# A hybrid decoder block on eight cores: another start of the weight stream, a longer warm-up, and the first expert tiles moved forward

## The chip, the cores and the metric

The program runs on all eight cores of one Trainium2 chip. The cores form two dies, cores 0 to 3 and cores 4 to 7. No core waits for another: each computes 64 of the 512 tokens and writes its own output. The metric is the device time in microseconds of the slowest core, taken as the median of several runs.

## The reference, cut to what matters

```
h = rms_norm(x)
q, k, v, g_ret, u_val, u_gate, gate_a, gate_b = split(h @ w_in)
a = retention_branch(q, k, v, g_ret)         # chunkwise retention, group norm, projection
b = conv_branch(u_val, u_gate)               # 31-tap causal depthwise conv, layer norm, projection
x = x + (sigmoid(gate_a) * a + sigmoid(gate_b) * b) @ w_out
hn = rms_norm(x)
x = x + peer_ffn(hn)                         # experts, below
return rms_norm(x)

# peer_ffn, for each of 512 tokens and 8 heads
scores = (hn @ w_query) . sub_keys           # two sets of 128 keys per head
16 best of each set -> 16 best sums          # expert = e1 * 128 + e2, of 16384
gates = softmax(best)
out = sum over 128 experts of gelu(hn . u_tab[e]) * gate * v_tab[e]
```

`x` is 512 x 1024 in float32, all weights are float32. Each token reads 128 rows of `u_tab` and 128 rows of `v_tab`, 1024 numbers each.

## The kernel before, in words

**Two parts.** The first part (the mixers) streams 34 blocks of weights of 1 MB each from memory through a ring of buffers, `wslot`. The 34 loads are issued by SyncE (line 344) in a fixed order; a load whose buffer is still in use waits for the projection that reads it last. The second part (the experts) takes the 64 tokens x 128 experts in 64 tiles of 128 rows. For each tile GpSimd issues an indirect DMA (line 817) that gathers 128 rows of a joined table (`u` and `v` side by side, 8 KB a row, 1 MB a tile) into one of eight buffers `rows`. TensorE broadcasts the tokens' `hn` to the 128 rows of the tile (job `BC`, `spread_rows`, line 631, into PSUM), VectorE multiplies the `u` half by it and sums it to 128 dot products (line 1150), ScalarE applies the gelu (line 764), VectorE multiplies by the gates (`weigh`, line 1141), and TensorE adds the `v` half, weighted, to an accumulator in PSUM bank 3 (`V`, `add_rows`, line 640). Only when `add_rows(g)` is done may GpSimd issue the gather of tile g + 8. The accumulator is opened by one matmul that copies the residual `x1` in (line 644).

**Orders.** Each engine runs one program written out by hand. TensorE's is listed once more as `JOBS` (lines 98 to 119): a job's number is the value of `pe_done` at which its result can be read, and the list also hands out the PSUM banks. So whatever moves in TensorE's program moves in `JOBS`.

**The start.** SyncE loads, in this order: the 128 x 128 identity (64 KB, line 349, a part of `consts`), the last 128 of the 512 rows of `x` (512 KB, tile 3 of `xr`), the small parameters `prm`, weight loads 0 and 1, the rest of `consts`, weight load 2, the rotary table, the other three tiles of `x`, and then weight loads 3 and on. Load 0 is the query weights (job `Q`), loads 1 and 2 are `UV`, 3 and 4 are `UG`, 5 is `K`. TensorE warms up with `WARM[0]` = 4 matmuls on zeros (line 449), transposes tile 3 of `x` (line 443, eight transposes, which need the identity), warms up with `WARM[1]` = 4 more, and waits for load 0 and for VectorE's copy of the transposes. Then come `Q` (line 399), a broadcast of the row norms (`RB`), `UV`, the transposes of the other three tiles, the rotary tables (`CS`), `UG`, `K` (line 479) and the rest. An fp32 matmul is two records in the trace, so four warm-up matmuls are eight records.

**From the mixers to the experts.** A "stage" is two of the eight heads; there are four. For stage s TensorE projects the queries (`QT{s}`, two parts, line 411), transposes them (`QX`), and multiplies with the keys (`PS`, line 613). VectorE ranks (`rank_first`, `pick`, `rank_second`, `pick`) and TensorE moves the chosen expert numbers across partitions (`across(u)`, job `TI`, line 586) so that `take_experts(u)` on VectorE can write the indices that GpSimd's gathers read, eight tiles for each u. `gates(s)`, `gates_across(s)` (job `TG`) and `take_gates(s)` do the same for the gates. TensorE runs stages 0, 1 and 2 first, then `gates_across(0)`, the parameter broadcast `spread_param(1)` (job `RW` 1, line 511), the residual (line 644), and only then the first `BC`. VectorE does all of stage 0 (with `take_experts(1)`, `gates(0)` and `take_gates(0)` in this order) before the first dot product.

Of the kernel before, what the change touches and what calls it, by code (L numbers as in the profile page):

```python
# [91 lines left out]
Z_SLOTS = 8  # L92
WARM = (4, 4)
SINGLES = 4
# [8 lines left out]
JOBS += [("HT", 0), ("HT", 1), ("QT0", 0), ("MS", 0), ("QT0", 1), ("QX", 0), ("PS", 0)]  # L103
for _s in range(1, STAGES - 1):
    JOBS += [(f"QT{_s}", 0), (f"QT{_s}", 1), ("TI", _s - 1), ("QX", _s), ("PS", _s)]
JOBS += [("TG", 0), ("RW", 1)]

# [3 lines left out]
TAKE_AT = {1: 4, 2: 9, 3: 16}  # L111
ROWS_AT = [list(batch) for batch in BATCHES[:-SINGLES]] + [[TILES - SINGLES, TILES - SINGLES + 1]] + [[g] for g in range(TILES - SINGLES + 2, TILES)] + [[], []]
for _k in range(len(BATCHES) + 1):
    JOBS += [("BC", g) for g in ROWS_AT[_k]]
    JOBS += [("V", g) for g in (BATCHES[_k - 1] if _k else ())]
    for _s in range(1, STAGES):
        JOBS += [("TI", SUBS * _s), ("TI", SUBS * _s + 1), ("TG", _s)] if TAKE_AT[_s] == _k else []
    JOBS += [(f"QT{STAGES - 1}", 0), (f"QT{STAGES - 1}", 1), ("QX", STAGES - 1), ("PS", STAGES - 1)] if _k == SCORE_AT else []
# [43 lines left out]
def build(nc, xw, weights, table, keys, consts, params, rowp, rope, out):  # L162
# [135 lines left out]
    bank_free = [sem(f"bank_free{i}") for i in range(8)]  # L298
    ident_in, cst_in, prm_in, rope_in, rowp_in, key_in = (sem(f"{n}_in") for n in ("ident", "cst", "prm", "rope", "rowp", "key"))
    x_in = [sem(f"x_in{i}") for i in range(WT)]  # L300
    w_in = [sem(f"w_in{i}") for i in range(len(SLOT_KB))]
    row_in = [sem(f"row_in{i}") for i in range(G_SLOTS)]
# [37 lines left out]
    def _(sp):  # L340
# [7 lines left out]

        sp.dma_start(ident, consts[:, 0:P]).then_inc(ident_in, 16)
        load_x(WT - 1)  # L350
        sp.dma_start(prm[:, :], params).then_inc(prm_in, 16)
        for i in range(2):
            load(i)
        sp.dma_start(cst[:, P:], consts[:, P:]).then_inc(cst_in, 16)
        load(2)
# [19 lines left out]
    def _(pe):  # L375
# [13 lines left out]
        def columns(job, parts, rhs, n):  # L389

            b = start((job, 0))
            for part in range(parts):
                load = FIRST_LOAD[job] + part
                weights_in(load)
                for j in range(2):
                    t = 2 * part + j
                    w = w_slot(load, 2)[:, j, :].rearrange("p (c m) -> p c m", c=DC)
                    for c in range(DC):
                        mm = pe.matmul(b[:, t * n:(t + 1) * n], w[:, c, :], rhs[:, c, :], start=(c == 0), stop=(c == DC - 1))  # L399
                end(mm)  # L400
# [36 lines left out]
        def window(tt):  # L437
            pe.wait_ge(x_in[tt], 16)
            for part in range(2):
                b = start(("XT", 2 * tt + part))  # L440
                for q in range(4):
                    c = 4 * part + q
                    mm = pe.transpose(b[:, q * P:(q + 1) * P], xr[:, tt, c * P:(c + 1) * P], ident)
                end(mm)
# [8 lines left out]

        pe.wait_ge(ident_in, 16)
        window(WT - 1)
# [139 lines left out]

        def score(s):

            for part in range(2):
                if s == 0:
                    pe.wait_ge(hnT_done, part + 1)  # L600
                if (s, part) == (0, 1):
                    row_sum(0, sq1_done, ss1)
                project_part(f"QT{s}", lambda c: hnT[:, c // 2, c % 2, :], DC, 2, 2 * P, part)
            if s in (1, 2):
                across(s - 1)
            pe.wait_ge(qrow_done, s + 1)
# [27 lines left out]
        def add_rows(g):  # L634
# [7 lines left out]
            end(mm)  # L642

        pe.matmul(psum[:, ACC, :], ident, x1[:, :], start=True, stop=False)
        for k in range(len(BATCHES) + 1):
            for g in ROWS_AT[k]:
                spread_rows(g)
            if k:
                for g in BATCHES[k - 1]:
                    if g >= TILES - 2:  # L650
                        pe.wait_ge(last_v_in[g - TILES + 2], 16)
                    pe.wait_ge(weigh_done, k)
                    add_rows(g)
            for s in range(1, STAGES):
                if TAKE_AT[s] == k:
# [3 lines left out]
            if k == SCORE_AT:  # L659
                score(STAGES - 1)  # L660
        row_sum(1, sqf_done, ssf)

    @block.scalar
    def _(act):
# [90 lines left out]
        for s in range(STAGES - 1):  # L755
            if s == 2:
                exp(0)
            scores_out(s)
        param_out(1)
        for k, batch in enumerate(BATCHES):  # L760
            if k == SCORE_AT:
                scores_out(STAGES - 1)
            act.wait_ge(dot_done, batch.stop)
            act.activation(ge[:, batch.start:batch.stop], dots[:, batch.start:batch.stop], ACT.Gelu).then_inc(gelu_done, 1)  # L764
            for s in RANK_AT:
                if RANK_AT[s] == k - 1:
                    exp(s)
# [14 lines left out]
    def _(pool):  # L782
        steps = [0]

        def step(ins):
            ins.then_inc(pool_step, 1)
            steps[0] += 1
            return steps[0]

        pool.memset(wide_w[:, :, :, :], 0.0).then_inc(zero_done, 1)  # L790
        pool.memset(mean512[:, :], 1.0 / (CH * P)).then_inc(pair_done, 1)
        pool.wait_ge(ident_in, 16)
        for half in range(2):
# [37 lines left out]
    def _(dve):  # L831
# [39 lines left out]
        inverse_square(slice(WT - 1, WT))  # L871
        dve.wait_ge(ident_in, 16)
        dve.wait_ge(rt3_done, 1)
# [253 lines left out]
        pick(0, 1)  # L1127
        take_experts(1)
        gates(0)
        take_gates(0)  # L1130

# [12 lines left out]
        for k, batch in enumerate(BATCHES):  # L1144
            for g in batch:
                u = rows[:, g % G_SLOTS, 0, :]
                dve.wait_ge(row_in[g % G_SLOTS], 16 * (g // G_SLOTS + 1))
                done(dve, ("BC", g))
                b = BANK["BC", g][0]
                dve.scalar_tensor_tensor(u, u, 1.0, psum[:, b:b + 2, :].rearrange("p b d -> p (b d)"), ALU.mult, ALU.mult,  # L1150
                                         accum_out=dots[:, g:g + 1]).then_inc(dot_done, 1)
                free(("BC", g), dot_done, g + 1)
            weigh(k)
# [35 lines left out]
def constants():  # L1189
# [3 lines left out]
    parts = {  # L1193
        "ident": np.eye(P), "hmask": (p[:, None] // HALF == np.arange(H)[None, :]),
        "qdecay": decays(np.arange(T)) / 8.0, "causal": (p[:, None] <= np.arange(T)[None, :] + P - T),
# [4 lines left out]
    }  # L1200
    return np.concatenate([parts[name] for name, _ in CONSTS], axis=1).astype(np.float32)

# [77 lines left out]
```

## Time and profile before

| | |
|---|---|
| time, median of 3 runs | 338.11 us (337.42 to 338.22) |
| time of the profiled execution | 339.21 us |
| span of its slowest core (core 1), first to last instruction | 337.3 us |
| what lies around the span | 1.9 us |
| spans of the other cores | 331.5 to 336.9 us |
| bytes moved by DMA, per core | 106.95 MB, mean 317 GB/s |
| of these: gathers, and all loads of the other queue | 67.11 MB and 39.42 MB |
| busy: TensorE, VectorE, ScalarE, GpSimd | 79%, 55%, 16%, 22% |

The table is of core 1. Spans start with a core's first instruction; "granted clock" is the share of full speed that TensorE's clock had, 0.5 being the lower of its two levels (1.2 GHz) and 1.0 the higher (2.4 GHz). A share of 1 for DMA means that all 16 DMA engines of the core were busy.

### The profile page before, as it was taken

Reading aid. Unit: us, or ns where it says so; the run is one execution under the profiler, and the core shown is the slowest. Engines: PE = TensorE matmul, PEld = TensorE weight load, DVE = VectorE, ACT = ScalarE, POOL = GpSimd, SP = SyncE. Lnnn points to the kernel's source line nnn. Section 1 sums busy time; section 2 is a strip of 40 time slices with the busy share of each in tenths; the row PEclk is TensorE's granted clock in tenths of the full one; section 3 lists DMA queues with packets and bytes.
Section 4 is the critical chain, followed back from the end, with each engine's and each line's share of the span. In section 5 each row is a group of like instructions: output and inputs, shape, how many; then the busy total and the mean of one; then the engine's idle time right before and its main releaser. Section 6 shows DMA issues by size and latency. Waiting matters only on the chain.

```text
span 337.3 us, 4633 instructions; the slowest of 8 cores (331.5 to 337.3 us)
## 1 busy us (share of the span) xinstructions
PE 267.4 (79%) x1614; PEld 131.3 (39%) x1614; DVE 184.1 (55%) x719; ACT 55.6 (16%) x112; POOL 74.5 (22%) x96
## 2 busy tenths in 40 slices
PE   7799999999999864685698589758776767658672
PEld 5798744689445443331234114212221121112110
DVE  2025399990411374169875887788544344344453
ACT  4042004014411412213001300030000000000003
POOL 1000036000030026004233225522242422423300
PEclk9679999999999999559789979996787877987799
DMA  7999999999999938997999999999999999999992
GB/s 183 318 344 343 330 354 337 356 349 332 325 313 329 341 119 279 299 372 243 328 329 334 351 331 327 336 337 348 336 344 315 344 338 341 340 341 326 349 336 84
DMA packets 15922, 106.95 MB, mean 317 GB/s; under 512 B 1782, under 2 KB 2422, under 8 KB 3484
## 3 DMA queue, kind: packets, MB, share of 16 engines
q0 software_dynamic: 9504, 67.11, 58.4%
q1 hardware_dynamic: 6252, 39.42, 34.8%
q8 instruction: 13, 0.21, 0.2%
q14 instruction: 9, 0.07, 0.1%
q10 hardware_dynamic: 144, 0.13, 0.1%
HBM read 106.40 MB, written 0.26 MB: 316 GB/s over the span
## 4 chain that ended last, share of the span: by engine, by line
PE 47%; DMA 28%; DVE 15%; issue 3%; another core or an unknown queue 2%; ACT 2%; POOL 1%; POOLq 0%; SPq 0%; DVEq 0%; ACTq 0%
DMA rows<-table,idx 21%; PE psum L411 8%; PE psum L640 7%; DVE rows L1150 7%; PE psum L399 7%; DMA rows<-table,last_idx 5%; PE psum L505 4%; PE psum L479 4%; PE psum L631 3%; PE psum L426 3%; DVE picked L1088 3%; DMA wslot<-weights 2%; PE psum L532 1%; PE psum L494 1%
## 5 line engine op out<-in xcount | busy, mean ns | idle before, releaser
L1150 DVE SCALAR_TENSOR_TENSOR rows<-rows,psum 128x1024 f32<-128x1024 f32 x64 | 78.1, 1221 | 56.6 <-DMA rows<-table,idx 42.4
L817 POOL DMA_INDIRECT rows<-table,idx x62 | 58.3, 940 | 151.9 <-PE psum L640 118.7
L631 PE MATMUL psum<-hsplit,sel 64*128 64x512 f32 x256 | 53.4, 509 | 47.2 <-DVEq L845 46.2
L640 PE MATMUL psum<-rows,wide_w 128*32 128x512 f32 x512 | 80.2, 753 | 1.9 <-DMA rows<-table,last_idx 1.9
L631 PEld LDWEIGHTS psum<-hsplit,sel 64*128 64x128 f32 x256 | 23.0, 217 | 92.7 <-DVEq L845 80.1
L640 PEld LDWEIGHTS psum<-rows,wide_w 128*32 128x32 f32 x512 | 15.2, 127 | 44.6 <-issue 31.7
L764 ACT ACTIVATE ge<-dots 128x2 f32<-128x2 f32 (+1 forms) x34 | 6.9, 203 | 154.8 <-DVE rows L1150 154.7
L915 DVE SCALAR_TENSOR_TENSOR cacc<-cpad,prm,cacc 128x64 f32<-128x64 f32 x120 | 30.2, 329 | 0.1
L399 PE MATMUL psum<-xT,wslot 128*128 128x96 f32 (+1 forms) x160 | 23.1, 317 | 2.3 <-DMA wslot<-weights 2.3
L399 PEld LDWEIGHTS psum<-xT,wslot 128*128 128x128 f32 x160 | 22.8, 232 | 3.4 <-issue 3.4
L411 PE MATMUL psum<-wslot,hT 128*64 128x512 f32 (+1 forms) x96 | 18.0, 524 | 0.0
L800 POOL TENSOR_TENSOR ktmp<-kraw,cs 128x512 f32<-128x512 f32 x4 | 5.3, 1358 | 46.8 <-ACT kraw L667 46.8
L411 PE MATMUL psum<-wslot,hnT 128*64 128x256 f32 x128 | 14.9, 381 | 0.1
L1141 DVE TENSOR_TENSOR wide_w<-ge,gm 128x16 f32<-128x16 f32 (+1 forms) x34 | 6.4, 187 | 14.6 <-ACT ge L764 13.6
L505 PE MATMUL psum<-scm,xr 128*128 128x256 f32 x64 | 14.0, 379 | 0.0
L479 PE MATMUL psum<-xT,wslot 128*128 128x512 f32 x32 | 13.9, 593 | 0.0
L505 PEld LDWEIGHTS psum<-scm,xr 128*128 128x128 f32 x64 | 12.2, 190 | 1.7
L1088 DVE SCALAR_TENSOR_TENSOR picked<-cst,pf,cande 128x20 bf16<-128x20 f32 (+1 forms) x64 | 12.0, 251 | 0.0
L411 PEld LDWEIGHTS psum<-wslot,hnT 128*64 128x64 f32 x128 | 9.7, 137 | 4.3 <-issue 0.8
L810 POOL CAST sel<-pair 128x64 fp32r<-128x64 f32 x16 | 2.9, 233 | 36.9 <-issue 36.9
L411 PEld LDWEIGHTS psum<-wslot,hT 128*64 128x64 f32 x96 | 6.7, 137 | 9.0 <-issue 7.7
L857 DVE TENSOR_TENSOR xT<-psum,prm 128x512 f32<-128x512 f32 x8 | 5.5, 692 | 6.2 <-DMA prm<-params 5.2
(177 smaller groups left out, 228.0 us busy)
## 6 DMA issues: line engine op xcount, KB each, us to landing
wslot<-weights SPq DMA_DIRECT2D x34, 1024.0 KB, 16.6
xr<-xw SPq DMA_DIRECT2D x4, 512.0 KB, 14.9
keyT<-keys SPq DMA_DIRECT2D x1, 1024.0 KB, 6.6
rows<-table,idx POOLq DMA_INDIRECT x62
cst<-consts SPq DMA_DIRECT2D x1, 173.0 KB, 10.7
thin_rope<-rope SPq DMA_DIRECT2D x1, 144.0 KB, 14.3
out<-x SPq DMA_DIRECT2D x1, 128.0 KB, 1.8
out<-x ACTq DMA_DIRECT2D x1, 128.0 KB, 2.0
```

The lines of the kernel that those rows point to most:

```text
L399: mm = pe.matmul(b[:, t * n:(t + 1) * n], w[:, c, :], rhs[:, c, :], start=(c == 0), stop=(c == DC - 1))
L411: mm = pe.matmul(b[half * T:(half + 1) * T, 0:n], lhs(c), w[:, q, half * n:(half + 1) * n], start=(c == 0), stop=(c == chunks - 1))
L426: mm = pe.matmul(b[half * T:(half + 1) * T, 0:2 * P], lhs(c), w[:, half * HD + piece * 2 * P:half * HD + (piece + 1) * 2 * P], start=(fres ...
L479: mm = pe.matmul(b, w[:, c, :], xT[:, c, :], start=(c == 0), stop=(c == DC - 1))
L505: mm = pe.matmul(b[:, j * H * T:(j + 1) * H * T], xr[:, mt, c * P:(c + 1) * P], scm[:, mt, :], start=(mt == 0), stop=(mt == WT - 1))
L631: mm = pe.matmul(psum[:, BANK["BC", g][half], :], sel[tok, g % NT, :], hsplit[tok, part, :], start=(part == 0), stop=(part == 1))
L640: mm = pe.matmul(psum[q * 32:(q + 1) * 32, ACC, :], wide_w[:, g % Z_SLOTS, th, NT - 1 - n:NT - 1 - n + T // 2], rows[:, slot, 1, half * HD ...
L764: act.activation(ge[:, batch.start:batch.stop], dots[:, batch.start:batch.stop], ACT.Gelu).then_inc(gelu_done, 1)
L817: pool.indirect_dma_start(rows[:, g % G_SLOTS, :, :].rearrange("p a d -> p (a d)"), None, table, bass.IndirectOffsetOnAxis(idx[:, g // SNT ...
L915: ins = dve.scalar_tensor_tensor(cacc[:, ch, :], src, PR("dww", ch * TAPS + k), cacc[:, ch, :], ALU.mult, ALU.add)
L1088: n_k = step(dve.scalar_tensor_tensor(picked[:, k, 0:n], C("iota")[:, 0:n], pf[:, s, k:k + 1], cande[:, s, 0:n], ALU.is_equal, ALU.mult, a ...
L1150: dve.scalar_tensor_tensor(u, u, 1.0, psum[:, b:b + 2, :].rearrange("p b d -> p (b d)"), ALU.mult, ALU.mult, accum_out=dots[:, g:g + 1]).t ...
```

## The change

Four things are changed.

1. Loads. Load 0, the query weights, is issued as two halves of 512 KB with a semaphore each, and TensorE waits for the second half only before the second half of `Q`. Tile 3 of `x` is loaded in two halves, the left by SyncE as its first DMA, the right by ScalarE on its own queue.
2. The identity is no longer loaded; GpSimd makes it with a memset and an `affine_select`.
3. The second warm-up has six matmuls in place of four.
4. Orders. TensorE issues `BC` 0, `BC` 1 and the residual matmul right after the scores of stage 1, ahead of stage 2. `gates_across(0)` comes before the scores of stage 2. `spread_param(1)` and ScalarE's `param_out(1)` go into the loop over the tiles (at k = 3). VectorE takes the first dot product right after `gates(0)`, and `take_experts(1)` and `take_gates(0)` come behind it.

```
-WARM = (4, 4)
+WARM = (4, 6)
...
-for _s in range(1, STAGES - 1):
-    JOBS += [(f"QT{_s}", 0), (f"QT{_s}", 1), ("TI", _s - 1), ("QX", _s), ("PS", _s)]
-JOBS += [("TG", 0), ("RW", 1)]
+JOBS += [("QT1", 0), ("QT1", 1), ("TI", 0), ("QX", 1), ("PS", 1), ("BC", 0), ("BC", 1)]
+JOBS += [("QT2", 0), ("TI", 1), ("QT2", 1), ("TG", 0), ("QX", 2), ("PS", 2)]
...
+ROWS_AT[0] = []
+FINAL_ROW_AT = 3
...
-        sp.dma_start(ident, consts[:, 0:P]).then_inc(ident_in, 16)
-        load_x(WT - 1)
+        sp.dma_start(xr[:, WT - 1, 0:HD], xw[SEQ - P:SEQ, 0:HD]).then_inc(x_in[WT - 1], 16)
         sp.dma_start(prm[:, :], params).then_inc(prm_in, 16)
-        for i in range(2):
-            load(i)
-        sp.dma_start(cst[:, P:], consts[:, P:]).then_inc(cst_in, 16)
+        sp.dma_start(wslot[0][:, 0:D], weights[0][:, 0:D]).then_inc(q_left_in, 16)
+        sp.dma_start(wslot[0][:, D:], weights[0][:, D:]).then_inc(w_in[0], 16)
+        load(1)
+        sp.dma_start(cst[:, P:], consts).then_inc(cst_in, 16)
...
-                weights_in(load)
+                if job == "Q":
+                    pe.wait_ge(q_left_in, 16)
+                else:
+                    weights_in(load)
                 for j in range(2):
+                    if job == "Q" and j == 1:
+                        weights_in(load)
...
+                if part == 1 and tt == WT - 1:
+                    pe.wait_ge(x_right_in, 16)
...
-        for s in range(STAGES - 1):
-            score(s)
-        gates_across(0)
-        spread_param(1)
-        pe.wait_ge(sel_done, 2 * TOKS)
-        pe.wait_ge(lo_done, 1)
-        pe.wait_ge(zero_done, 1)
...
+        query(0, 0)
+        row_sum(0, sq1_done, ss1)
+        query(0, 1)
+        match(0)
+        query(1, 0)
+        query(1, 1)
+        across(0)
+        match(1)
+        pe.wait_ge(sel_done, 2 * TOKS)
+        pe.wait_ge(lo_done, 1)
+        pe.wait_ge(zero_done, 1)
+        spread_rows(0)
+        spread_rows(1)
         pe.matmul(psum[:, ACC, :], ident, x1[:, :], start=True, stop=False)
+        query(2, 0)
+        across(1)
+        query(2, 1)
+        gates_across(0)
+        match(2)
...
+            if k == FINAL_ROW_AT:
+                spread_param(1)
...
+        act.dma_start(xr[:, WT - 1, HD:], xw[SEQ - P:SEQ, HD:]).then_inc(x_right_in, 16)
+        act.wait_ge(x_right_in, 16)
         squares(WT - 1)
...
-        param_out(1)
         for k, batch in enumerate(BATCHES):
...
+            if k == FINAL_ROW_AT:
+                param_out(1)
...
+        pool.memset(ident, 1.0).then_inc(ident_done, 1)
+        pool.wait_ge(ident_done, 1)
+        pool.affine_select(ident, ident, [[-1, P]], ALU.is_equal, 0.0, base=0, channel_multiplier=1).then_inc(ident_done, 1)
...
-        take_experts(1)
         gates(0)
-        take_gates(0)
...
             for g in batch:
...
+                dot(g)
+                if g == 0:
+                    take_experts(1)
+                    take_gates(0)
```

`query(s, part)` is one part of `QT{s}`, `match(s)` is `QX` and `PS` of stage s: together they are the old `score(s)`. `dot(g)` is the body that stood in VectorE's loop (lines 1146 to 1152).

## Rows read from the trace of the kernel before

**Rows 1.** Spans and mean granted clock of four of the eight cores
```profile
core 0: 333.2 us, clock 0.896
core 1: 337.3 us, clock 0.876
...
core 4: 336.7 us, clock 0.888
core 5: 332.0 us, clock 0.886
```

**Rows 2.** Stretches of core 1: length, busy us of engines, granted clock, DMA share, GB/s
```profile
12.00:20.00 8.00, 8.00 (x40) 8.00 (x39) 1.87 (x4) 0.38 (x1) 0.00 (x0) 0.50 0.99 320
121.00:128.00 7.00, 4.34 (x42) 3.13 (x40) 5.92 (x54) 2.02 (x4) 3.02 (x3) 1.00 0.12 16
152.50:155.50 3.00, 2.29 (x20) 0.89 (x24) 2.70 (x13) 1.49 (x2) 1.62 (x2) 1.00 0.29 63
170.00:318.00 148.00, 110.16 (x678) 35.49 (x670) 87.92 (x312) 11.89 (x34) 48.71 (x52) 0.83 0.99 338
```

**Rows 3.** The stretch 121 to 128 us of core 5, same columns
```profile
121.00:128.00 7.00, 5.96 (x42) 4.30 (x42) 5.10 (x44) 2.27 (x4) 5.61 (x6) 0.76 0.82 298
```

**Rows 4.** The stretch 121 to 128 us of core 2, same columns
```profile
121.00:128.00 7.00, 6.43 (x38) 4.35 (x38) 4.58 (x41) 2.27 (x4) 5.17 (x7) 0.55 0.92 343
```

**Rows 5.** TensorE of core 1 in order of time, 0 to 40 us
```profile
6.39 1.89 PE L449 MATMUL psum<-hs 128*128 128x256 f32 x8
10.55 6.17 PE L399 MATMUL psum<-xT,wslot 128*128 128x64 f32 x32 [2.27 <-DMA wslot<-weights]
...
38.27 1.91 PE L479 MATMUL psum<-xT,wslot 128*128 128x512 f32 x4
```

**Rows 6.** TensorE of core 0 in order of time, 0 to 45 us
```profile
10.73 3.75 PE L399 MATMUL psum<-xT,wslot 128*128 128x64 f32 x32 [1.54 <-DMA wslot<-weights]
...
19.02 3.81 PE L399 MATMUL psum<-xT,wslot 128*128 128x96 f32 x32 [0.71 <-DMA wslot<-weights]
...
34.51 10.92 PE L479 MATMUL psum<-xT,wslot 128*128 128x512 f32 x25
```

**Rows 7.** Core 1, DMA issues of short stretches before 4.2 us: KB, us to landing
```profile
xr<-xw SPq DMA_DIRECT2D x1, 512.0 KB, 4.2
...
wslot<-weights SPq DMA_DIRECT2D x1, 1024.0 KB, 8.3
prm<-params SPq DMA_DIRECT2D x1, 78.0 KB, 4.8
...
wslot<-weights SPq DMA_DIRECT2D x1, 1024.0 KB, 14.3
```

**Rows 8.** The page's costliest groups: GpSimd's largest elementwise work at the start
```profile
L800 POOL TENSOR_TENSOR ktmp<-kraw,cs 128x512 f32<-128x512 f32 x4 | 5.3, 1358 | 46.8 <-ACT kraw L667 46.8
```

**Rows 9.** Gathers issued by GpSimd, core 1: the first and the ninth
```profile
124.38 1.13 POOL L817 DMA_INDIRECT rows<-table,idx  x1 [26.24 <-DVE idx L1108]
...
152.25 0.94 POOL L817 DMA_INDIRECT rows<-table,idx  x1 [18.28 <-PE psum L640]
```

**Rows 10.** Gathers issued by GpSimd, core 5: the first and the ninth
```profile
120.79 1.13 POOL L817 DMA_INDIRECT rows<-table,idx  x1 [26.25 <-DVE idx L1108]
...
140.49 0.94 POOL L817 DMA_INDIRECT rows<-table,idx  x1 [10.11 <-PE psum L640]
```

**Rows 11.** Core 1 in order of time, from stage 2 to the first `V`
```profile
136.39 0.17 DVE L1108 CAST idx<-psum 128x8 uint32<-128x8 f32 x1 [5.79 <-remote]
...
140.19 2.07 PE L511 MATMUL psum<-thin_rows 6*128 6x512 f32 x2
...
142.19 2.08 PE L644 MATMUL psum<-x,cst 128*128 128x512 f32 x2
...
148.36 1.22 PE L631 MATMUL psum<-hsplit,sel 64*128 64x512 f32 x4 [0.23 <-DVEq L845]
...
149.51 2.87 PE L640 MATMUL psum<-rows,wide_w 128*32 128x512 f32 x16
```

More of the change, by code:

```diff
@@ L115 @@
     JOBS += [("V", g) for g in (BATCHES[_k - 1] if _k else ())]
+    JOBS += [("RW", 1)] if _k == FINAL_ROW_AT else []
     for _s in range(1, STAGES):
@@ L298, in build @@
     bank_free = [sem(f"bank_free{i}") for i in range(8)]
-    ident_in, cst_in, prm_in, rope_in, rowp_in, key_in = (sem(f"{n}_in") for n in ("ident", "cst", "prm", "rope", "rowp", "key"))
+    ident_done, cst_in, prm_in, rope_in, rowp_in, key_in = (sem(n) for n in ("ident_done", "cst_in", "prm_in", "rope_in", "rowp_in", "key_in"))
     x_in = [sem(f"x_in{i}") for i in range(WT)]
+    x_right_in, q_left_in = sem("x_right_in"), sem("q_left_in")
     w_in = [sem(f"w_in{i}") for i in range(len(SLOT_KB))]
@@ L452, in _ @@
         warm(WARM[0])
-        pe.wait_ge(ident_in, 16)
+        pe.wait_ge(ident_done, 2)
         window(WT - 1)
@@ L594, in gates_across, with query, match @@
             end(mm)
[L596 to L605, printed above, removed]
+        def query(s, part):
+            if s == 0:
+                pe.wait_ge(hnT_done, part + 1)
+            project_part(f"QT{s}", lambda c: hnT[:, c // 2, c % 2, :], DC, 2, 2 * P, part)
+        def match(s):
             pe.wait_ge(qrow_done, s + 1)
@@ L659, in _ @@
             if k == SCORE_AT:
-                score(STAGES - 1)
+                query(STAGES - 1, 0)
+                query(STAGES - 1, 1)
+                match(STAGES - 1)
         row_sum(1, sqf_done, ssf)
@@ L788, in step @@
             return steps[0]
+        pool.memset(ident, 1.0).then_inc(ident_done, 1)
+        pool.wait_ge(ident_done, 1)
+        pool.affine_select(ident, ident, [[-1, P]], ALU.is_equal, 0.0, base=0, channel_multiplier=1).then_inc(ident_done, 1)
         pool.memset(wide_w[:, :, :, :], 0.0).then_inc(zero_done, 1)
         pool.memset(mean512[:, :], 1.0 / (CH * P)).then_inc(pair_done, 1)
-        pool.wait_ge(ident_in, 16)
+        pool.wait_ge(ident_done, 2)
         for half in range(2):
@@ L871, in _ @@
         inverse_square(slice(WT - 1, WT))
-        dve.wait_ge(ident_in, 16)
+        dve.wait_ge(ident_done, 2)
         dve.wait_ge(rt3_done, 1)
@@ L1127, in _, with dot @@
         pick(0, 1)
-        take_experts(1)
         gates(0)
-        take_gates(0)
+        def dot(g):
+            u = rows[:, g % G_SLOTS, 0, :]
+            dve.wait_ge(row_in[g % G_SLOTS], 16 * (g // G_SLOTS + 1))
+            done(dve, ("BC", g))
+            b = BANK["BC", g][0]
+            dve.scalar_tensor_tensor(u, u, 1.0, psum[:, b:b + 2, :].rearrange("p b d -> p (b d)"), ALU.mult, ALU.mult,
+                                     accum_out=dots[:, g:g + 1]).then_inc(dot_done, 1)
+            free(("BC", g), dot_done, g + 1)
         def weigh(k):
@@ L1145, in _ @@
             for g in batch:
[L1146 to L1152, printed above, removed]
+                dot(g)
+                if g == 0:
+                    take_experts(1)
+                    take_gates(0)
             weigh(k)
@@ L1193, in constants @@
     parts = {
-        "ident": np.eye(P), "hmask": (p[:, None] // HALF == np.arange(H)[None, :]),
+        "hmask": (p[:, None] // HALF == np.arange(H)[None, :]),
         "qdecay": decays(np.arange(T)) / 8.0, "causal": (p[:, None] <= np.arange(T)[None, :] + P - T),
@@ L1200, in constants @@
     }
-    return np.concatenate([parts[name] for name, _ in CONSTS], axis=1).astype(np.float32)
+    return np.concatenate([parts[name] for name, _ in CONSTS[1:]], axis=1).astype(np.float32)
 def rotary_tables(core):
```

## The prediction

> **What bounds the kernel now.** I read the spans of the cores first, then the busy share of the DMA engines over the span, then stretches of single cores, and last the order of time at the start and between 120 and 155 us.
>
> The cores fall into two groups [rows 1]: 1, 3 and 4 need 336.7 to 337.3 us, the other five 331.5 to 333.6 (0 and 5 are shown, and 1 and 4 of the others). The time of the program is that of the slowest, so it is set by the first group.
>
> In the long stretch of the gathers core 1 moves 338 GB/s at a DMA share of 0.99 [rows 2]. So the end is set by the bytes, at about 337 GB/s, and by the time in which the engines have nothing to do. TensorE's 79% hides a second bound: in the first part its chain decides when the first gather is issued.
>
> Core 1 has two holes. In 121 to 128 us the DMA share is 0.12, so 7.0 x 0.88 = 6.2 us are lost; in 152.5 to 155.5 it is 0.29, so 3.0 x 0.71 = 2.1 us are lost [rows 2]. In core 5 the first stretch has 0.82, so 1.3 us are lost [rows 3], and the second hole isn't there. The difference, 4.9 and 2.1 us, covers the 5.3 us between the spans.
>
> The first hole opens when the last weights have landed and no gather is in flight. Core 1 issues its first gather at 124.38, core 5 at 120.79 [rows 9, 10]. The 3.6 us between them come from the start: in core 1 the granted clock is 0.50 from 12 to 20 us [rows 2], its `Q` takes 6.17 us where core 0's takes 3.75, and its `K` begins at 38.27 where core 0's begins at 34.51 [rows 5, 6]. Ahead of the fall TensorE sat 2.27 us waiting for load 0 in core 1 and 1.54 us in core 0, which did not fall [rows 5, 6]. The clocks of cores 3 and 4 fell too, after waits of the same kind. So the clock, and with it the time of the whole program, hangs on a wait of some 2 us between 8 and 11 us.
>
> The second hole opens because eight buffers are full and the ninth gather waits for the first `V`: it is issued at 152.25 in core 1 and at 140.49 in core 5 [rows 9, 10]. In core 1 VectorE and ScalarE sit 5.8 us for a release that the trace can't name, up to 136.39; then `RW` 1 and the residual take 2.07 and 2.08 us at the low clock, and the first `V` starts at 149.51 [rows 11]. The dies differ here: cores 0 to 3 all have the unnamed wait, and all four a hole of about 2 us near 150; cores 4 to 7 have neither.
>
> **The change part by part.**
>
> Identity on chip: a memset and a select over 128 x 128. The trace has no `affine_select`. From below it costs 0.2 us (the memset of such a tile); from above 1.36 us, the largest elementwise instruction there, of four times the elements [rows 8]. With the start at 0.7 us it is done by 1.1 to 2.5 us. It is first needed by the transposes, which wait for `x` anyhow (1.17 + 4.2 = 5.4 us [rows 7]). I take 0. The 64 KB less in the stream are 0.2 us at 337 GB/s, for every core.
>
> `x` in halves on two queues: the same bytes. One 64 KB load less stands ahead of them, and SyncE issues the first at 0.74 in place of 1.17, so the transposes start up to 0.5 us earlier. A loss is possible if the second queue only shares the engines: then the right half lands when the whole did, 0.
>
> Query weights in halves: load 0 landed at 2.11 + 8.3 = 10.4 us, `prm` at 1.64 + 4.8 = 6.4 us [rows 7]. So 1 MB took 4.0 us, and the left half should land 2.0 us before the whole, plus 0.4 for what is gone ahead of it: about 8.0 us, the right half at 10.0. Each half of `Q` takes 3.75 / 2 = 1.9 us [rows 6], so the right half is there when it is wanted.
>
> The longer warm-up: two matmuls more are 4 records at 1.89 / 8 us, 0.95 us, at the high clock [rows 5], and twice that at the low one. Before, the warm-up ended at 8.28 and the wait ran to 10.55. Now it begins at about 6.0, has 12 records (2.8 us), and ends at about 8.8, after the left half has landed. The wait that preceded the fall of the clock is gone: 0 us where 2.27 stood. If TensorE is at the low clock there, the warm-up lasts up to 5.7 us and ends at 11.7, 1.2 us after the old start of `Q`. The wait for load 2 (below) hides most of that.
>
> What is late next: load 2 lands at 3.52 + 14.3 = 17.8 us in core 1 [rows 7], and none of this moves it by more than 0.2. In core 0 `UV`'s second half already waited 0.71 us for it [rows 6]. `Q` 8.8 to 12.6, `UV`'s first half from load 1 (about 13.1) to 16.8, then 0.8 us of waiting. So TensorE has two short waits, of 0.5 and 0.8 us, where it had one of 2.27, and from there the stream of loads paces it up to `K`. That bounds the gain for a core whose clock never fell: `K` at 34.51 at present, and not more than about 1 us before that (0 to 1; I take 0.5). For a core whose clock fell the gain is 38.27 - 34.0 = 4.3 us (3.7 to 4.8).
>
> From `K` to the first gather TensorE has no wait for DMA in any core and the order is unchanged, so the first gather moves by as much: to about 120.1 in core 1, 120.3 in core 5. The first hole goes from 6.2 to about 0.9 us in cores 1, 3 and 4 (5.3 gained; 4.9 to 6.2), and from 1.3 to 0.9 in the others.
>
> The new orders. `across(0)` stays where it was, so no gather is issued later. `BC` 0 and 1 and the residual (1.22 + 1.22 + 2.08 = 4.5 us at the low clock [rows 11], half at the high one) move ahead of stage 2, and `RW` 1 goes into the loop. Behind them wait `QT2`, `across(1)` and the scores of stage 2. `across(1)` feeds gathers 8 to 15, which wait for `V` anyhow. VectorE's first dot waits for row tile 0 (some 6 us after issue, 126 us), about when `gates(0)` is done; behind it wait `take_experts(1)` and `take_gates(0)`, for 1.2 us, and these are needed only by `weigh(0)`. In core 1 the stretch from `RW` 1 to the first `V` was 149.5 - 140.2 = 9.3 us; left in it are `BC` 2 and 3, 2.4 us at most. 6.9 less the 4.5 (or 2.3) that moved ahead of stage 2 leaves 2.4 to 4.6 us; I take 4, since TensorE is at the high clock before stage 2. With the start's 4.3 the ninth gather comes at 152.25 - 4.3 - 4 = 144. Eight tiles of 1 MB are 8 x 3.1 = 25 us; begun at 122 they have landed at 147, and a gather needs some 3 us from issue to flow (124.38 to the end of the hole), so 144 is just in time. I take 1.6 of the 2.1 us (0.5 to 2.1) in cores 0 to 3, and 0 in cores 4 to 7. `RW` 1 in the loop costs 1 to 2 us of a TensorE that isn't the bound there: 0.
>
> **The sum**, per core. Core 1: 337.3 - 5.3 - 1.6 - 0.2 = 330.2. Core 4, without the second hole: 336.7 - 5.3 - 0.2 = 331.2. Core 5: 332.0 - 0.4 - 0.2 = 331.4. Core 0: 333.2 - 0.4 - 1.6 - 0.2 = 331.0. The slowest is then about 331.3, and with the 1.9 us around the span 333.2. The profiled execution was 1.1 us above the median of the runs, so the median should be 332.1.
>
> One rule speaks for a smaller start. The left half is 512 KB, and loads one behind the other go from landing to landing: load 0 in 4.0 us after `prm`, and loads 1 and 2 with the rest of `consts` in 7.4 us after load 0 [rows 7], which is 2.27 MB at 307 GB/s, without a visible fixed part. The Trainium skill (DMA: Bandwidth & Descriptors, section Bandwidth) advises DMAs of 1 MiB or more, and gives a fixed part of some 2 us to each. If that part weren't hidden by the queue, the right half would land at about 12 and `Q` end there at 14; by the landings shown here it doesn't, and the sum above goes by these.
>
> **The rivals.**
>
> (a) The clock still falls in some core. The start has shorter waits, but also two new ones, and where a core's clock falls differs from core to core by luck: 3 of 8 fell, after 1.8 to 2.3 us, none after 1.6 or less. Then that core keeps its 6.2 us hole, and the order alone helps it: 337.3 - 1.6 - 0.2 = 335.5 in cores 0 to 3, 336.5 in cores 4 to 7, so 336.3 to 337.3 as a median. Against it: the longest wait I get is 0.8 us.
>
> The Trainium skill (TensorE: Matmul & The Clock Gate, Part 1) says that the same kernel shows a different number of slow matmuls from run to run; the split of 3 to 5 among equal cores agrees. By that rule eight cores are eight chances, which is why (a) keeps 15 in 100.
>
> (b) The hole near 150 stays in cores 0 to 3, because the unnamed 5.8 us grow with the new order or fall ahead of the first dot. Then core 0 ends at 333.2 - 0.4 - 0.2 = 332.6, and the median is 333.4.
>
> (c) The rate falls, and the kernel is slower. Place: the gathers of all cores. If the memory behind several cores is the limit, holes in one are filled by the others. The gathers are 67.11 MB, 199 us at 337 GB/s, so 1% of rate is 2.0 us; the 6.0 us that I forecast are used up at 3.0% (327 GB/s), and beyond 3.5% the change is slower: at 4% 340. Against it: with core 3 in its hole, core 2 moved 343 GB/s, against core 1's 338 in the long stretch, 1.5% [rows 4, 2]. The Trainium skill (DMA: Bandwidth & Descriptors, section Bandwidth) puts the memory's limit at about 358 GB/s per core when both cores of a domain stream; 338 lies under it.
>
> (d) Nothing is gained at the start, because the stream of loads paces TensorE anyhow. For cores 0 and 5 this is so nearly true that I gave them 0.5 us. For 1, 3 and 4 it isn't: their `K` starts 3.8 us after that of the others.
>
> **How the numbers follow.** The forecast (no fall of the clock, holes closed as above) has 70 in 100: 330.3 to 333.3. (a) has 15, (b) 8, (c) 4, and 3 are left for no change at all. The range that leaves out no more than 2 in 10 takes in the forecast, (b) and the lower half of (a): 330.2 to 336.6. A measurement of this kernel tells 0.3%, 1 us, from no change. Faster than 337.1: the forecast, (b), and most of (a), 0.88. Same: the rest of (a) and the 3, 0.07. Slower: 0.05.
>
> **What would show it.** A granted clock of 1.0 from 12 to 20 us in all eight cores, `Q` starting at 8 to 9.5 us with a wait for the left half under 0.5 us, `K` at 33.5 to 34.6 in all cores; the first gather at about 120.2 in all; DMA share in 121 to 128 above 0.85 everywhere; the ninth gather at 136 to 145; spans of the eight cores within 2.5 us of each other. The prediction is wrong if a core still shows 0.50 early on, if the share in 121 to 128 us stays low with an early first gather (then loads, not TensorE, were late), or if the rate in the long stretch is below 330 GB/s.

## The result, and the profile after

The changed kernel takes 337.26 us (median of 20 runs, 335.23 to 338.65), the kernel before, run beside it, 339.4 (20 runs). The ratio is 0.995, with an interval of 0.9932 to 0.9967. It is faster by half a per cent, where 1.8% was forecast, and 337.26 us lies outside the range of 330.2 to 336.6. Of the 5.2 us between 337.26 and the forecast of 332.1, 1.3 are not the change's: the kernel before had shown 338.11 in the three runs that the prediction had, and 339.4 in twenty. In some executions the cores of one die ran over 1% longer at a lower clock than those of the other; the ratios and the medians of spans leave these out.

Spans and mean granted clock of all cores after, as in [rows 1]:

```profile
core 0: 331.9 us, clock 0.890
core 1: 335.6 us, clock 0.884
core 2: 332.3 us, clock 0.898
core 3: 336.7 us, clock 0.876
core 4: 333.7 us, clock 0.839
core 5: 330.8 us, clock 0.841
core 6: 333.7 us, clock 0.893
core 7: 331.2 us, clock 0.892
```

The slowest core is at 336.7, where it was at 337.3. The fastest is at 330.8, so the spread that was to shrink to 2.5 us is 5.9.

Stretches of core 3, the slowest (length, busy us of the engines, granted clock, DMA share, GB/s), against [rows 2]:

```profile
12.00:20.00 8.00, 6.27 (x33) 6.08 (x32) 1.88 (x4) 0.00 (x0) 0.00 (x0) 0.66 1.00 312
121.00:128.00 7.00, 4.34 (x23) 2.57 (x21) 5.99 (x53) 2.74 (x5) 3.96 (x5) 0.70 0.30 95
152.50:155.50 3.00, 3.00 (x18) 0.61 (x10) 2.97 (x19) 0.00 (x0) 1.22 (x2) 0.67 1.03 339
170.00:318.00 148.00, 104.75 (x628) 32.96 (x618) 82.94 (x290) 11.49 (x32) 44.91 (x48) 0.83 0.99 338
```

Read from the bottom. The rate is 338 GB/s, as before. The hole at 152.5 is gone: a DMA share of 1.03 where 0.29 stood. The hole at 121 is not: 0.30, so 4.9 us are lost in it. And at the top the granted clock is 0.66, so it still fell. Core 0, whose clock did not fall, loses 7.0 x 0.19 = 1.3 us in that stretch, as much as core 5 lost before [rows 3]:

```profile
121.00:128.00 7.00, 6.04 (x32) 3.50 (x34) 6.32 (x49) 2.27 (x4) 5.47 (x6) 0.76 0.81 301
```

Where it fell is in the order of time. TensorE of core 3 after, `Q`, then `UV`, then `K` (against [rows 5]):

```profile
8.70 3.85 PE L407 MATMUL psum<-xT,wslot 128*128 128x64 f32 x32 [0.51 <-DMA wslot<-weights]
...
14.55 10.61 PE L407 MATMUL psum<-xT,wslot 128*128 128x96 f32 x64 [1.73 <-DMA wslot<-weights]
...
36.85 3.63 PE L489 MATMUL psum<-xT,wslot 128*128 128x512 f32 x8
```

`Q` starts 1.9 us earlier than in core 1 before and runs at full clock. Then TensorE waits 1.73 us for load 1, the granted clock goes from 1.00 to 0.50 at about 14.5, and `K` starts at 36.85. The wait has moved from one side of `Q` to the other.

In core 1 after, the wait is still in front of `Q`:

```profile
5.74 2.76 PE L459 MATMUL psum<-hs 128*128 128x256 f32 x12
10.06 5.56 PE L407 MATMUL psum<-xT,wslot 128*128 128x64 f32 x32 [1.57 <-DMA wslot<-weights]
...
37.78 2.77 PE L489 MATMUL psum<-xT,wslot 128*128 128x512 f32 x6
```

The longer warm-up (12 records, 2.76 us) ended at 8.50, and the left half of the query weights landed at about 9.9. Core 0 after has two waits and no fall, and its `K` is where it was before (34.51, [rows 6]):

```profile
14.23 3.81 PE L407 MATMUL psum<-xT,wslot 128*128 128x96 f32 x32 [1.08 <-DMA wslot<-weights]
19.10 3.81 PE L407 MATMUL psum<-xT,wslot 128*128 128x96 f32 x32 [1.06 <-DMA wslot<-weights]
...
34.59 10.92 PE L489 MATMUL psum<-xT,wslot 128*128 128x512 f32 x25
```

The first and the ninth gather of core 3 after (GpSimd in order of time), against [rows 9]:

```profile
122.96 1.13 POOL L845 DMA_INDIRECT rows<-table,idx  x1 [26.24 <-DVE idx L1136]
...
140.90 0.94 POOL L845 DMA_INDIRECT rows<-table,idx  x1 [8.36 <-PE psum L640]
```

The ninth is issued 18 us after the first in place of 28, 11.3 us earlier than in core 1 before. From the start of `K` to the first gather every core before needed 86.1 us, and so did six of the eight after (the other two are cores 4 and 5, at 87.6 and 87.7; the last section says why). So a `K` that comes late makes the first gather late by as much.

### The profile page after: what moved, and what is told of

Same layout as the page of the kernel before. It is cut to its first block, busy times and chain, and to the rows that moved or that the text cites. A ratio compares the mean times of both kernels' runs of the same rounds, so it can differ in the third digit from the quotient of the medians.

```text
span 336.7 us, 4647 instructions; the slowest of 8 cores (330.8 to 336.7 us)
## 1 busy us (share of the span) xinstructions
PE 270.1 (80%) x1618; PEld 130.0 (39%) x1618; DVE 184.1 (55%) x719; ACT 55.6 (16%) x112; POOL 74.8 (22%) x98
## 4 chain that ended last, share of the span: by engine, by line
PE 44%; DMA 42%; DVE 7%; issue 2%; ACT 2%; POOL 1%; SPq 0%; DVEq 0%; POOLq 0%; ACTq 0%
DMA rows<-table,idx 33%; PE psum L419 10%; PE psum L640 6%; PE psum L407 5%; DMA rows<-table,last_idx 5%; PE psum L515 4%; PE psum L489 4%; DVE rows L1164 4%; DMA wslot<-weights 4%; PE psum L434 3%; PE psum L631 3%; POOL rows L845 1%; PE psum L542 1%; PE psum L504 1%; PE psum L621 1%
## 5 line engine op out<-in xcount | busy, mean ns | idle before, releaser
L640 PE MATMUL psum<-rows,wide_w 128*32 128x512 f32 x512 | 84.4, 790 | 3.3 <-DMA rows<-table,last_idx 2.1
L631 PEld LDWEIGHTS psum<-hsplit,sel 64*128 64x128 f32 x256 | 22.7, 214 | 93.1 <-DVEq L873 86.1
L640 PEld LDWEIGHTS psum<-rows,wide_w 128*32 128x32 f32 x512 | 15.9, 131 | 48.7 <-issue 34.0
L407 PE MATMUL psum<-xT,wslot 128*128 128x96 f32 (+1 forms) x160 | 21.8, 305 | 2.2 <-DMA wslot<-weights 2.2
L407 PEld LDWEIGHTS psum<-xT,wslot 128*128 128x128 f32 x160 | 21.4, 220 | 3.6 <-DMA wslot<-weights 1.9
L489 PEld LDWEIGHTS psum<-xT,wslot 128*128 128x128 f32 x32 | 6.0, 190 | 7.2 <-issue 7.2
```

The costliest lines, as they stand in the source:

```text
L489: mm = pe.matmul(b, w[:, c, :], xT[:, c, :], start=(c == 0), stop=(c == DC - 1))
L631: mm = pe.matmul(psum[:, BANK["BC", g][half], :], sel[tok, g % NT, :], hsplit[tok, part, :], start=(part == 0), stop=(part == 1))
L640: mm = pe.matmul(psum[q * 32:(q + 1) * 32, ACC, :], wide_w[:, g % Z_SLOTS, th, NT - 1 - n:NT - 1 - n + T // 2], rows[:, slot, 1, half * HD ...
```

## The experiments

Two theories stood against each other. **A**: all of the gain is that of the orders; the start gives nothing, because its waits only moved, and a core whose clock falls at the start sets the time. **B**: the gain is the start's. Rivals C, D and E are named in the expectations. The four chips were not alike, so each ratio is to the kernel before on the same chip. "Die 0" and "die 1" below are the median spans of cores 0 to 3 and 4 to 7 over the runs, "slowest" the median of the slowest core, "fell" the number of cores, in the one profile, whose clock was low before 25 us.

| run | warm-up, loads, orders | ratio (interval) | die 0 | die 1 | slowest | fell |
|---|---|---|---|---|---|---|
| before, beside 1 to 4 | 4, old, old | 1 | 335.3 | 333.1 | 337.0 | 3 (profile above) |
| 1 | 4, old, new | 0.9963 (0.9934 to 0.9992) | 333.0 | 332.4 | 335.9 | 1 |
| 2 | 6, new, old | 0.9975 (0.9953 to 0.9997) | 334.6 | 333.1 | 336.3 | 3 |
| 3 | 10, new, new | 0.9913 (0.9882 to 0.9945) | 332.6 | 333.0 | 334.4 | 0 |
| 4 | 9, old, new | 0.9936 (0.9909 to 0.9963) | 332.9 | 333.0 | 335.1 | 0 |
| before, beside 5 to 8 | 4, old, old | 1 | 334.3 | 332.1 | 336.6 | |
| 5, the changed kernel | 6, new, new | 0.9946 (0.992 to 0.9971) | 331.8 | 331.1 | 334.6 | 3 |
| 6 | 10, new, new | 0.9909 (0.9874 to 0.9943) | 331.2 | 331.4 | 333.6 | 0 |
| 7 | 6 and 4 more, new, new | 0.9941 (0.991 to 0.9973) | 331.6 | 332.2 | 334.6 | 1 |
| 8 | 0, new, new | one run, 337.57 us | | | 335.7 | 8 |

**Run 1, the orders alone.** The new orders on the old start (identity loaded, whole query weights, `WARM = (4, 4)`).

> The order edits alone, on the old start (identity loaded, whole query weights, 4 warm-up matmuls). Theory A (the gain of the change is that of the orders, which close the hole near 150 us in cores 0 to 3, and the start gives nothing because its waits only moved): ratio 0.994 to 0.996, in the profile no hole near 150 us, first gather at 124 to 125 us in cores whose clock fell at the start. Rival B (the gain is that of the start): ratio 1.000, within 0.002.

Ratio 0.9963. The hole near 150 us is gone in all eight cores. In the one core whose clock fell, the first gather is at 125.0. Die 0 gains 2.3 us, die 1 0.7. The ratio is at the edge of what theory A expected, and rival B's 1.000 lies just outside the interval. The start is that of the kernel before, where three cores fell; here it is one. So the number of cores in a single profile is no measure of a start, and is added up over profiles below.

**Run 2, the start alone.** The new loads and `WARM = (4, 6)`, the old orders.

> The start edits alone (identity on chip, halves, 6 warm-up matmuls), old orders. Theory A: ratio 0.998 to 1.001; still two to four cores whose granted clock is 0.50 at 11 to 20 us, after a wait for load 1 between Q and UV of 1.5 us or more or for the left half ahead of Q; the hole near 150 us is back. Rival B: ratio 0.995, with the hole near 150 us.

Ratio 0.9975: less than the orders, and just clear of 1. Three cores fell: core 1 after 2.07 us of waiting ahead of `Q`, core 3 after 0.34 and 0.49 around it and 1.41 for load 1, and core 6 after only 0.83 and 0.18. The ninth gather is at 146 to 152 us again in cores 0 to 3. The two ratios multiply to 0.9938, the change is at 0.995 and 0.9946: two small gains that add within their intervals. B falls; A had the start at nothing, and it is 0.25%.

**Run 3, a longer warm-up.**

```
-WARM = (4, 6)
+WARM = (4, 10)
```

> The changed kernel with 10 matmuls in the second warm-up in place of 6 (about 1.9 us more), so that Q starts at about 10.6 us and ends when load 1 has landed. Theory A (the waits of 1.5 to 1.8 us at 8 to 14.5 us make the clock fall, and K is paced by the loads in a core whose clock doesn't fall, so a later Q costs nothing): no core below full clock before 25 us, K at 34 to 35 us in all cores, first gather at 120 to 121.5, ratio to the kernel before 0.985 to 0.990. Rival C (the falls at the start have another cause, or the longer warm-up is a cost that reaches the first gather): K 1.5 to 2 us later, ratio 0.997 to 1.003.

Ratio 0.9913, and no clock fell before 25 us. `K` starts at 34.0 to 35.2 in seven cores. In core 3 the clock fell at 28, after two waits of 0.79 and 0.65 us for loads, and its `K` starts at 36.13. Expected was 0.985 to 0.990: the cause was right, its worth too high. In four cores (0, 1, 4 and 5) the granted clock was 0.81 from 105 us, and their first gathers came at 121.5 to 122.0, later than the 120 to 121.5 expected; core 5 is the slowest of the profile.

**Run 4, the old loads with a longer warm-up.** The new orders, the old start, `WARM = (4, 9)`.

> The old start (identity loaded, whole query weights) with 9 matmuls in the second warm-up in place of 4, and the new orders. Theory A: what counts at the start is that TensorE has no wait, not when Q begins; Q at about 10.8 to 11.2 us, no wait over 0.8 us behind it, no fall of the clock, ratio 0.985 to 0.991, within 0.003 of the run with 10. Rival D (halves and the identity on chip are what makes it early): 0.994 or more.

No clock fell, ratio 0.9936: 0.0023 above run 3, within the 0.003 that theory A allowed, but above its range of 0.985 to 0.991 and a hair under rival D's 0.994. Three cores have `K` at 34.3 to 34.6, five at 35.5 to 36.1. In these five the transposes took 1.94 us where they took 1.07 in the three, the 18 records of the warm-up took 4.6 to 5.3 us in place of 4.05, and `Q` began only at 12.75 to 13.3. So TensorE ran for a time at half its rate there, though the profile's rows give a granted clock of 1.00 for it. The transposes began at 6.2 to 7.0 us in all eight cores, and not later in the five, so the later `x` (4.6 to 5.4 us in run 3) is not enough to explain them. Whether the early `x` has a use of its own is not shown; the intervals of runs 3 and 4 overlap.

**Runs 5 and 6, the changed kernel and the longer warm-up side by side.**

> The changed kernel once more, beside the run with 10 warm-up matmuls on the same chip. Theory A: ratio 0.993 to 0.997; in the profile at least one core with the granted clock at 0.50 between 11 and 20 us and its K at 36 us or later. Rival C (a longer warm-up gains nothing): equal to the run with 10 within 0.002.

> The changed kernel with 10 matmuls in the second warm-up, again. Theory A: ratio 0.988 to 0.993 and 0.003 or more below the changed kernel. Rival C: equal to it within 0.002, and the first 0.991 was chance.

0.9946 and 0.9909, medians 336.63 and 335.5 us. The intervals overlap, but the two kernels were also timed on the same chip: of the 12 executions of the changed kernel only one (335.22) was below the slowest of the 8 with the longer warm-up (335.76). TensorE of core 0 in run 6:

```profile
5.92 4.48 PE L459 MATMUL psum<-hs 128*128 128x256 f32 x20
10.23 3.68 PE L407 MATMUL psum<-xT,wslot 128*128 128x64 f32 x32
...
18.36 3.81 PE L407 MATMUL psum<-xT,wslot 128*128 128x96 f32 x32 [0.62 <-DMA wslot<-weights]
...
33.85 11.35 PE L489 MATMUL psum<-xT,wslot 128*128 128x512 f32 x26
```

`Q` starts at 10.23, later than in core 0 after (9.19), and `K` starts at 33.85, earlier (34.59). What counts is not when `Q` begins but that nothing behind it waits long. Two cores of run 6 still lost their clock, at 28 to 29 us, after a wait for `UG`'s loads. Core 4:

```profile
27.53 8.98 PE L407 MATMUL psum<-xT,wslot 128*128 128x96 f32 x64 [0.40 <-DMA wslot<-weights]
36.35 9.20 PE L489 MATMUL psum<-xT,wslot 128*128 128x512 f32 x21
```

It is the slowest of that profile (333.9 us; core 0 has 328.9). Rival C falls.

In run 5 the fall of a clock does not go by the length of the wait. TensorE of core 1, whose clock fell at about 11.6 us, and then of core 4, which did not fall:

```profile
8.85 1.97 PE L407 MATMUL psum<-xT,wslot 128*128 128x64 f32 x16 [0.41 <-DMA wslot<-weights]
11.08 3.24 PE L407 MATMUL psum<-xT,wslot 128*128 128x64 f32 x16 [0.26 <-DMA wslot<-weights]
```

```profile
11.47 2.00 PE L407 MATMUL psum<-xT,wslot 128*128 128x64 f32 x16 [1.05 <-DMA wslot<-weights]
...
19.17 3.81 PE L407 MATMUL psum<-xT,wslot 128*128 128x96 f32 x32 [1.48 <-DMA wslot<-weights]
```

**Run 7, a bridge over the second wait.**

```
+        warm(4)
         columns("UV", 2, xT[:, :, SEQ - CW:], CW)
```

> The changed kernel with four warm-up matmuls more between RB and UV (about 1.9 us), over the wait for load 1; the wait for the left half ahead of Q is left open. Theory A: no fall of the clock after the wait for load 1, falls only where the wait ahead of Q is 1 us or more (one or two cores of eight), ratio 0.990 to 0.996, between the changed kernel and the run with 10. Rival C: as the changed kernel, 0.995 or more.

Ratio 0.9941, the slowest span that of the changed kernel. No clock fell between `Q` and `UV`; one fell at 12 us after 1.51 us ahead of `Q`, its `K` is at 37.99, and that core was the slowest (334.7). A bridge over one of two waits leaves the slowest core where it was. As expected.

**Run 8, no second warm-up.** `WARM = (4, 0)`, a single execution, with a profile.

> The changed kernel with no second warm-up at all: the suspected wait ahead of Q grows to 2.5 to 4 us. Theory A: the granted clock is 0.50 at 11 to 20 us in seven or eight cores, K at 36.5 to 38.5 us and the first gather at 123 to 124.5 in these, slowest span 336 to 338 us. Rival C (the falls have another cause than TensorE's waits): as many cores with a fall as in the changed kernel, two to four.

All eight cores fell. The wait ahead of `Q` is 1.91 to 3.73 us. Core 1, `Q` and `K`:

```profile
10.48 7.06 PE L407 MATMUL psum<-xT,wslot 128*128 128x64 f32 x32 [3.73 <-DMA wslot<-weights]
...
38.09 7.49 PE L489 MATMUL psum<-xT,wslot 128*128 128x512 f32 x17
```

And its stretch 12 to 20 us, at a granted clock of 0.50:

```profile
12.00:20.00 8.00, 8.00 (x39) 8.00 (x39) 1.52 (x4) 0.00 (x0) 0.00 (x0) 0.50 1.00 318
```

`K` is at 35.0 to 38.4 and the first gather at 121.1 to 124.5, where 36.5 to 38.5 and 123 to 124.5 were expected: three cores are earlier. The slowest span is 335.7, just under the 336 to 338 expected: in this one execution the kernel with all eight clocks fallen is 1.1 us slower than the median of run 5, with three.

**The falls of all profiles together.** Before 25 us the granted clock fell in 13 of the 40 cores with four or six warm-up matmuls (before, after, runs 1, 2 and 5), in 1 of 8 with the bridge, in 8 of 8 with none, and in 0 of 72 with nine or ten (runs 3, 4, 6 and 9 to 14). In 4 of these 72 it fell at about 28 us.

**Runs 9 to 14, on two chips that hold the clock.** Both gave 344.9 to 345.7 us for the kernel before. Stretch 42 to 64 us of core 7 in run 9:

```profile
42.00:64.00 22.00, 22.00 (x84) 9.11 (x83) 19.47 (x67) 4.74 (x6) 7.85 (x6) 0.81 1.01 341
```

The granted clock is 0.81, a level between the two. It began at 37 to 40 us in cores 6 and 7, and at 51 to 56 in the others, while TensorE was busy all the time; the first gather is at 125 to 127 us in cores 0 to 3 and up to 130 in core 7, with `K` at 33.2 to 36.0.

Run 9 and run 13 are the new loads, `WARM = (4, 10)` and the old orders. Runs 11 and 14 are run 3 again. Runs 10 and 12 are run 3 with the query weights as one load:

```
-        sp.dma_start(wslot[0][:, 0:D], weights[0][:, 0:D]).then_inc(q_left_in, 16)
-        sp.dma_start(wslot[0][:, D:], weights[0][:, D:]).then_inc(w_in[0], 16)
+        load(0)
```

> The new start with 10 matmuls in the second warm-up, and the old orders. Theory A (start and orders are two gains that add, the orders worth some 2 us in cores 0 to 3 alone): the hole near 150 us is back in cores 0 to 3 if the unnamed wait of stage 2 is there, ratio 0.993 to 0.997, 0.002 to 0.005 above the run with the new orders. Rival E (with no fall of the clock the orders are worth nothing): 0.991, equal within 0.001.

> The new orders, the identity on chip and x in halves, 10 matmuls in the second warm-up, but the query weights as one load of 1 MB. Theory A (K is paced by the loads, so when Q begins does not count, only that TensorE doesn't wait): Q at 10.4 to 11.5 us, K at 34 to 35 in cores without a fall, ratio 0.989 to 0.993, equal to the run with halves within 0.002. Rival D (the halves are worth their earlier Q): 0.994 or more.

> The changed kernel with 10 matmuls in the second warm-up, beside the run with whole query weights on the same chip. Theory A: 0.989 to 0.993 on a chip whose cores keep full clock up to 105 us; on one where the clock is held at 0.81 from 40 or 55 us, 0.994 to 0.997, as TensorE then is late for another reason.

> The same with the query weights as one load. Theory A: equal to the run with halves within 0.002, K at 33.5 to 34.6 us in the cores whose clock doesn't fall. Rival D (halves are worth their earlier Q): 0.003 or more slower.

> The new start with 10 warm-up matmuls and the old orders, beside the same with the new orders. Theory A: cores 0 to 3 lose 1.5 to 3 us in a hole near 150 us; on a chip without an early hold of the clock these are then the slowest, and the ratio is 0.002 to 0.005 above the new orders. Rival E: equal within 0.001.

> The changed kernel with 10 warm-up matmuls. Theory A: no hole near 150 us in any core; 0.989 to 0.993 without an early hold of the clock, 0.996 with one.

| run | query weights, orders | ratio (interval) | die 0 | die 1 | slowest |
|---|---|---|---|---|---|
| 9 | halves, old | 0.9955 (0.9926 to 0.9984) | 339.9 | 339.6 | 342.1 |
| 13 | halves, old | 0.9981 (0.9954 to 1.0008) | 339.8 | 339.5 | 342.1 |
| 11 | halves, new | 0.9963 (0.9936 to 0.999) | 337.6 | 338.9 | 342.0 |
| 14 | halves, new | 0.9967 (0.9936 to 0.9997) | 337.6 | 338.9 | 341.9 |
| 10 | whole, new | 0.996 (0.9924 to 0.9995) | 337.8 | 339.9 | 342.1 |
| 12 | whole, new | 0.9965 (0.9932 to 0.9998) | 337.6 | 339.6 | 341.4 |

Halves or whole makes no difference (0.9963 and 0.9965 side by side, `K` at 33.2 to 34.1 in run 12 and no earlier, 33.7 to 35.8, in run 11). Rival D falls for the halves. For the identity on chip no run stands alone. The ratios of runs 10 and 12 were expected at 0.989 to 0.993 or equal to the halves; the first was missed, on a chip with 0.81 early.

By the ratio rival E would hold: old and new orders are equal within the intervals. The dies tell more. The new orders bring die 0 from 339.9 to 337.6, the same 2.3 us as in run 1, and die 1 0.6. But on these chips the slowest core was one of die 1 in 45 of the 46 executions behind this table's first four lines, and so the time hardly moves. The stretch 152.5 to 155.5 us of core 3, run 13 and then run 14:

```profile
152.50:155.50 3.00, 2.13 (x16) 0.60 (x8) 2.52 (x9) 0.69 (x2) 1.87 (x2) 1.00 0.24 87
```

```profile
152.50:155.50 3.00, 1.06 (x6) 0.60 (x8) 2.51 (x6) 1.67 (x3) 0.27 (x1) 1.00 1.03 344
```

The hole is there with the old orders and gone with the new. With it goes the unnamed wait of stage 2 [rows 11]. Who waited for whom in core 3 of run 13 (total us, times, longest):

```profile
ACT qrow L757 <- remote: 7.5, 1, 7.5
...
DVE idx L1121 <- remote: 5.0, 1, 5.0
```

These two are in each of cores 0 to 3, and in no core of die 1, in all four profiles with the old orders (before and runs 2, 9 and 13). With the new orders most cores have neither; single cores have a shorter one (up to 3.6 us) on VectorE, and four have one of 7.4 or 7.5 us on ScalarE without a hole (core 6 after, core 3 of runs 3 and 11, core 1 of run 14). So the new orders take the wait out of the way or off the path; which of their moves does it, what VectorE and ScalarE wait for there, and why only die 0 has it stay open. No run was made that takes it apart.

## Why the prediction was wrong, by its own steps

**Identity on chip, forecast 0.** Right as far as the profile tells. The memset takes 0.20 us and the select 0.29, nearer to the lower end; both are done by 1.4 us. **`x` in halves.** Too small: the transposes start at 4.6 to 5.9 us where they started at 5.5 to 7.2, 0.7 to 1.5 us earlier core by core, where up to 0.5 was forecast.

**The left half at about 8.0 us, load 1 at about 13.1.** Over the eight cores the left half landed between 7.3 and 10.1 us: in core 3 at 1.71 + 6.9 = 8.6, in the other two cores that fell, 1 and 6, at 9.9 and 10.1. Load 1 landed between 12.9 and 14.5, last in core 3. The estimates came from one core's landings and took the 4.0 us of the whole load as divisible by two. Why the landings are so far apart is not shown.

**"The wait that preceded the fall of the clock is gone."** This is the step that failed. In the profile after, cores 1 and 6 waited 1.57 and 1.14 us ahead of `Q` and fell; core 3 waited 0.51 there and 1.73 behind it and fell. I had worked out the two waits that come instead, 0.5 and 0.8 us, from landings of one core; they measured up to 1.73 and 1.06. And I judged them harmless by "none fell after 1.6 or less". That bound does not hold: a core fell after 1.14, one in run 2 after 0.83, one in run 5 after 0.41 and 0.26, and in run 6 two after less than 1 us. Core 0 had two waits of 1.1 and kept its clock, and core 4 of run 5 kept it after 1.48. So the length of the single wait doesn't decide, and a row of five cores that did not fall was too little for a limit; what does decide stays open. That TensorE's waits at the start are the cause is shown by the counts: 0 of 72 cores fell before 25 us with the waits filled, 8 of 8 with the longest waits. Rival (a), with 15 in 100, was the case that came; its 336.3 to 337.3 holds the measured 337.26, by luck in part, as the orders gained more than it took and the kernel before measured 1.3 us higher than it had been taken.

**`K` up to 1 us earlier in a core whose clock never fell (I took 0.5).** 34.59 in core 0, where it was 34.51, and 33.4 to 34.7 in the five cores whose clock held, where it was 33.9 to 35.0: next to nothing. The stream of loads paces it, as rival (d) said; so the first hole of such a core stayed at 1.3 us where 0.9 was forecast.

**The orders.** The gain was close, the way to it was not. 1.6 us were forecast for cores 0 to 3 and 0 for the others; run 1 shows 2.3 and 0.7. The forecast moved the ninth gather of core 1 by 4 us through the orders and left the unnamed wait where it was. In fact the ninth gather came 15 to 18 us after the first in cores 0 to 3, where it came 27 to 28 after it before: some 10 us, because the unnamed wait went too. It came at 136 to 142, inside the 136 to 145 of the signs. That the gain is nevertheless near 1.6 is due to the hole, which could give back no more than its 2.1 us. `take_experts(1)` and `take_gates(0)` behind the first dot, and `RW` 1 in the loop, cost nothing that shows: the share in 170 to 318 us is 0.99, as before. No run has them alone.

**The sum.** Its second failure. I took the eight spans of one profiled execution and moved each. A core's span changes from run to run, and the slowest of eight is always a late one. In run 6, with no early fall, the median core has 331.3 us, just what the sum gave for its slowest, while the slowest core has 333.6. So even without an early fall the gain is 0.9%, not 1.8%; how much of the rest goes to the clocks that fell at 28 us is not separated. The sum also has a slip: the two losses of core 1, 4.9 and 2.1 us more than core 5's, make 7.0 and not the 5.3 between the spans, and by it core 1, which had fallen, would end at 330.2, ahead of core 0 at 331.0, which had not. The slowest core by the sum was core 5, so the forecast hardly rests on this.

**The rate (rival c).** 338 GB/s in 170 to 318 us, before and after; with the hole near 150 us closed, and in run 6 most of the first one too, it did not fall (336 to 338 in all cores of run 6). The TensorE page and the DMA page of the Trainium skill stood for rivals (a) and (c). The fixed part of some 2 us that the prediction takes from the Trainium skill stands in DMA: Bandwidth & Descriptors under Anatomy of one DMA, for transfers that GpSimd issues; the loads here are SyncE's, and in runs 11 and 12 two halves cost no more than the whole. The Trainium skill also has the point at which the clock changes vary from run to run of one and the same kernel (TensorE: Matmul & The Clock Gate, Part 1); 3 of 8 before, 3 of 8 after and 3 of 8 in run 5, not the same cores, agree with that.

A version that beats both kernels is the changed one with `WARM = (4, 10)`: 0.9913 and 0.9909 to the kernel before, each clear of 1, against 0.995 and 0.9946 for the changed kernel. The advantage over the changed kernel itself was measured side by side on one chip only: 1.1 us. On the two chips with 0.81 early it was 0.9963 and 0.9967, and the changed kernel was not run there.

## What to carry to other kernels

Where the time is that of the slowest of eight cores, ask whether any core still has the slow event, and not how much of it is gone on average: with three of eight cores fallen (run 5) and with one (run 7) the slowest span was 334.6, and with none before 25 us (run 6) it was 333.6. A transfer brought forward ahead of a stream that paces the engine does not shorten the work, it moves the wait; filler work up to the point where the stream is ahead took it away here. And sum up over several executions, by die and by slowest core, before a forecast rests on which core is last.

## What the runs showed of the hardware

A third level of the granted clock, 0.81, which the profile before did not have. In some profiles it came at 104.6 to 105.7 us in pairs of neighbouring cores (4 and 5 after and in run 2; 0 and 1, 4 and 5 in run 3) or in a whole die (cores 4 to 7 in run 1), on two other chips at 37 to 56 us in all eight, each time in full work. The stretch 106 to 120 us of core 5 after:

```profile
106.00:120.00 14.00, 12.62 (x92) 7.36 (x87) 6.89 (x43) 3.77 (x8) 0.00 (x0) 0.81 0.97 341
```

What it costs can be read from the stretch between the start of `K` and the first gather, which is 86.1 to 86.2 us in every core without it: 87.5 to 87.7 when it comes at 105, so about 1.5 us, and 90.0 to 95.9 when it comes at 37 to 56, so 4 to 10 us. The Trainium skill (TensorE: Matmul & The Clock Gate, Part 1) tells of a limiter that takes a die to 13/16 of the clock when several of its cores run dense matmuls; the level agrees with 0.81, and in run 1 it is all of die 1, but in the profile after it is two cores and not a die.
